# Expert weight rows dealt to partitions in runs of four, with transposes that read every fourth column

## The diff under test

Of each half of 512 rows, partition p now gets the four neighbouring rows 4p to 4p + 3 in place of rows p, 128 + p, 256 + p and 384 + p. So chunk j of a half holds the rows j, j + 4, j + 8 and so on, and the transposes that make the stationary operands read every fourth column from column j, in place of 128 neighbouring columns. The products, the slots and the sizes of the transfers are the same.

```diff
                 cs = slice(4 * half, 4 * half + 4)
                 sp_.dma_start(wslot[slot][:, cs, :], mats[t][0, bass.ds(e, 1), 512 * half:512 * half + 512, :]
-                              .rearrange("a (c p) n -> p (a c) n", p=P)).then_inc(signal_sem, 16)
+                              .rearrange("a (p c) n -> p (a c) n", p=P)).then_inc(signal_sem, 16)
...
-                    mm = turn(ps[3][:, P * j:P * j + P], Xg[:, P * j:P * j + P])
+                    mm = turn(ps[3][:, P * j:P * j + P], Xg[:, j:512:4])
                 mm.then_inc(sem("x_turned"), 1)
...
-                    mm = turn(ps[3][:, P * j:P * j + P], a_sb[:, P * j:P * j + P])
+                    mm = turn(ps[3][:, P * j:P * j + P], a_sb[:, j:512:4])
                 mm.then_inc(sem("act_turned"), 1)
```

## The computation

```python
def expert_block(args):
    e, toks = args
    xb = h[toks].astype(F32)
    gt = xb @ p['w_gate'][e] + p['b_gate'][e]
    up = xb @ p['w_up'][e] + p['b_up'][e]
    gt = jnp.minimum(gt, SWIGLU_LIMIT)
    up = jnp.clip(up, -SWIGLU_LIMIT, SWIGLU_LIMIT)
    glu = gt * jax.nn.sigmoid(gt * SWIGLU_ALPHA)
    return ((up + 1.0) * glu) @ p['w_down'][e] + p['b_down'][e]
```

## Baseline

| | |
|---|---|
| time, median of 3 runs | 1438.26 us (1431.89 to 1451.55) |
| span of the profiled execution | 1438.6 us |
| TensorE matmul busy | 1346.5 us (94%) |
| TensorE weight load busy | 571.9 us (40%) |
| VectorE busy | 449.5 us (31%) |
| ScalarE busy | 228.3 us (16%) |
| moved by DMA | 453.52 MB in 126,775 packets, mean 315 GB/s |
| granted TensorE clock | 0.7 to 0.9 or more of full speed in each fortieth of the span |

### Its profile

One profiled execution on the slowest core, in us unless ns is written; L12 is line 12 of the kernel. 1 busy time (PEld: TensorE's weight loads), 2 busy tenths in 40 slices (PEclk: granted clock), 3 DMA queues, 4 the chain that ended last, 5 costly groups with the idle time before them and its releaser, 6 DMA issues.

```text
span 1438.6 us, 16339 instructions
## 1 busy us (share of the span) xinstructions
PE 1346.5 (94%) x6529; PEld 571.9 (40%) x6530; DVE 449.5 (31%) x882; ACT 228.3 (16%) x448; POOL 72.8 (5%) x90
## 2 busy tenths in 40 slices
PE   5999998989999999999999999999999999999995
PEld 3778798762233333333333323333333333233332
DVE  2439466671322222222222222222222222222226
ACT  3253222121011111111111111111111111111113
POOL 5000164110000000000000000000000000000000
PEclk9999899979899999999999999999999999999998
DMA  9866120487889899999999999999989999999950
GB/s 326 262 235 230 59 86 37 161 333 286 328 350 375 351 365 376 375 374 375 375 375 374 373 376 373 374 375 374 366 351 369 376 374 375 376 373 374 378 215 31
DMA packets 126775, 453.52 MB, mean 315 GB/s; under 512 B 6575, under 2 KB 8323, under 8 KB 126220
## 3 DMA queue, kind: packets, MB, share of 16 engines
q1 hardware_dynamic: 123888, 449.64, 80.0%
q10 hardware_dynamic: 2844, 3.28, 0.7%
HBM read 449.38 MB, written 3.52 MB: 315 GB/s over the span
## 4 chain that ended last, share of the span: by engine, by line
PE 85%; DVE 8%; ACT 3%; issue 2%; DVEq 1%; DMA 0%; SPq 0%; ACTq 0%
PE ps L2062 47%; PE ps L2039 6%; PE ps L1603 6%; PE ps L2055 5%; PE ps L2114 4%; PE ps L1554 3%; DVE mem L1443 3%; PE ps L1716 3%; PE ps L2119 2%; PE ps L1574 2%; DVE mem L939 2%; ACT mem L847 1%; DVE mem L1425 1%; ACT mem L861 1%; PE ps L1863 1%
## 5 line engine op out<-in xcount | busy, mean ns | idle before, releaser
L2062 PE MATMUL ps<-mem 128*64 128x512 f32 x3072 | 685.6, 599 | 0.0
L2062 PEld LDWEIGHTS ps<-mem 128*64 128x64 f32 x3072 | 213.2, 138 | 446.4 <-issue 446.3
L1421 DVE TENSOR_SCALAR mem<-ps 128x512 f32<-128x512 f32 x32 | 22.1, 692 | 576.3 <-PE ps L2062 576.3
L2114 PE MATMUL ps<-mem 128*128 128x512 f32 x256 | 127.2, 618 | 27.0 <-DVE mem L1443 26.0
L1554 PE MATMUL ps<-mem 128*128 128x128 f32 (+5 forms) x567 | 89.0, 284 | 20.1 <-ACT mem L861 12.6
L1443 DVE SCALAR_TENSOR_TENSOR mem<-ps,mem 128x512 f32<-128x512 f32 x128 | 93.0, 747 | 30.5 <-PE ps L2114 29.8
L2039 PE MATMUL ps<-mem 128*64 128x512 f32 (+1 forms) x384 | 94.1, 607 | 0.9 <-ACT mem L841 0.9
L847 ACT ACTIVATE mem<-ps 128x512 f32<-128x512 f32 x32 | 19.1, 598 | 475.4 <-PE ps L2039 475.4
L1554 PEld LDWEIGHTS ps<-mem 128*128 128x128 f32 (+5 forms) x567 | 64.2, 142 | 65.1 <-issue 59.7
L1425 DVE TENSOR_SCALAR mem<-ps 128x512 f32<-128x512 f32 x32 | 22.1, 692 | 208.0 <-PE ps L2062 208.0
L2114 PEld LDWEIGHTS ps<-mem 128*128 128x128 f32 x256 | 43.1, 188 | 107.8 <-DVE mem L1443 62.3
(11 more groups left out here) (271 smaller groups left out, 794.0 us busy)
## 6 DMA issues: line engine op xcount, KB each, us to landing
mem<-in_w_gate_dram SPq DMA_DIRECT2D x64, 2048.0 KB, 8.9
mem<-in_w_up_dram SPq DMA_DIRECT2D x64, 2048.0 KB, 11.2
mem<-in_w_down_dram SPq DMA_DIRECT2D x64, 2048.0 KB, 13.4
mem<-in_w_ada_dram SPq DMA_DIRECT2D x12, 2048.0 KB, 9.8
mem<-in_w_in_dram SPq DMA_DIRECT2D x5, 2048.0 KB, 11.4
mem<-in_w_out_dram SPq DMA_DIRECT2D x1, 4096.0 KB, 13.1
x_scratch<-mem SPq DMA_DIRECT2D x1, 1056.0 KB, 21.8
mem<-x_scratch SPq DMA_DIRECT2D x1, 1056.0 KB, 5.0
```

Source lines behind the costliest of these rows:

```text
L2062: mm = pe.matmul(bank_[64 * h:64 * h + 64, :], lhsT[:, s0:s0 + 64], w[:, k, 512 * h:512 * h + 512], start=(bias is None and k == 0), stop= ...
L2114: pe.matmul(ps[6 + k % 2][:, :], PTz[h][:, P * t:P * t + P], o_sb[:, :], start=True, stop=True)\
```

## A guess before measuring

TensorE was taken to set the pace over the 32 experts. On 1,438 us, 0 us from the transfers and about half of 6 us for stepped loads gave 1,441 us, 8 in 10 between 1,431 and 1,464 us.

## On the chip

Run time went up by 0.7%.

The changed kernel takes 1448.45 us (median of 20 runs, 1442.44 to 1462.71); the kernel before took 1440.4 us in 20 runs beside it (1430.56 to 1451.55). The ratio is 1.007, with a 95% interval from 1.0039 to 1.0102, that is 10 us, from 6 to 15 (the two medians alone differ by 8 us): a small loss, clear of the noise and inside 2%. Runs over 1.5% above the fastest of the same kernel count in the medians but not in ratios and intervals; only the last experiment has any, six of 23 runs of the kernel before. The span of the profiled execution is 1440.6 us, 1438.6 us before.

A forecast was written before the change was run, and what follows sets the result against it.

The forecast's parts named there:

- Cheaper transfers bring nothing: Weight stream of the 32 experts: transfers need less engine time or land sooner, but TensorE never waits for weights; 0 us.
- Half of the loads' extra time: Two stepped transpose sets per expert: a quarter more load time, 0.1 us twice, times 32, 6 us; about half taken.
- The rival that would have made it slower: Stepped transpose loads take twice as long, unhidden: 27 us, 1,465 us; two and a half times, 1,479 us; slower chance 0.10.

The follow-up runs named there:

- the last experiment: Three placement-tile transposes done twice to fill TensorE's wait, in the changed kernel and in the kernel before: 1446.38 us (ratio 1.0043) and 1442.52 us (1.0044).

## Afterwards

### Why the prediction was right, and where it was not

The forecast was a change within 2%, at 1,441 us, between 1,431 and 1,464. The time is 1448.45 us beside 1440.4 us of the kernel before. The time lies in that range and within 2%, but the forecast growth was 3 us and the measured one is 8 by the medians and 10 by the ratio: the sum was too small, and a range 33 us wide held the time all the same.

**The main cause of the loss is the stepped load of the transposes' stationary operand.** With only the transposes made to read every fourth column, the kernel lost as much as with the whole change (ratio 1.0066, interval 1.0028 to 1.0105); with only the weight rows loaded in longer runs it lost nothing (1.0011, interval 0.9978 to 1.0044). A stepped load takes 209 ns where a load of neighbouring columns takes 140. An expert takes 33.99 us where it took 33.81, and 0.18 x 32 = 5.8 us.

**Cheaper transfers bring nothing: right.** The prediction argued that TensorE never waits for a weight and that the transfer queue waits for TensorE. After the change the DMA engines are busy 0.89 of a stretch in place of 0.94, and TensorE's waits are the same 22.5 and 10.6 us. The saved time became idle time of the DMA engines. The queue's longer wait for TensorE, 964.8 us where it was 953.7, is another matter: with only the longer runs it was 956.0 us, with only the stepped transposes 962.8, so it grew mostly because the experts became longer.

**Half of the loads' extra time was taken into the sum: the step that failed.** The prediction allowed 0.1 us in each of an expert's two sets of four stepped transposes, 6 us in all, if a quarter more load time showed, and took about half of that. Four loads went from 0.42 to 0.56 us, a third more, and the matmuls hid a part of it: four transposes went from 0.63 to 0.72 us, 0.09 us in each of the two sets. With only the gathered rows' set stepped, an expert took 33.91 us, half of the growth, so the activation's set let the other half through: ScalarE's copy of it, which had followed another copy of ScalarE, now waits for the transposes. The prediction gave no reason for halving and had itself seen little slack there. The term is 5.8 us in place of 3.

**The clock had no term.** The loss is 8 us by the medians and 10 by the ratio (6 to 15), and the loads explain 5.8, which lies at the interval's lower end. In the changed kernel's profile one expert took 35.70 us: the granted clock was 0.50 (1.2 GHz) for some 3.5 us right behind the transposes, after TensorE's busy share had fallen to 1.13 of 2 us and, in the transposes, to 1.59 of 2 us. The Trainium skill (TensorE: Matmul & The Clock Gate, Part 1) says that TensorE's clock is gated to one of two levels by how busy the engine has been; the 0.50 of this stretch agrees with the lower one. Such a fall costs 1.7 us. The expert ahead of it was busy 1.14 and 1.59 of 2 us in the same places and kept the full clock, so what sets a fall off is not shown.

With only the transposes stepped three of the later 29 experts had such a fall, and with a step of two columns three; the kernel before, the longer runs alone and the kernel with only one set stepped showed none among theirs. By these three profiles, seven falls in all, an estimate is 2.3 falls or 4 us per execution, and 5.8 + 4 is the 10 us of the ratio.

The mean clock of the runs goes the same way: 0.977 for the changed kernel, 0.979 with only the transposes stepped and 0.977 at a step of two, beside 0.982 with only the longer runs and 0.981 for the kernel before. Where the mean clock is the same, 0.978 to 0.980, the changed kernel's seven runs have a median of 1446.3 us and thirteen runs of the kernel before one of 1439.8, so 6.5 us are left. None of this is an experiment on the clock. The one that was made, filling TensorE's wait between the transposes with repeated work, took the falls out of the profile and brought the mean clock of the changed kernel's runs to 0.981, but the times of that pair (1446.38 us with the step, 1442.52 us without) spread too widely to say how much of the loss is the clock's.

**The rival that would have made it slower** held that every stepped read is a fresh access and that loads take twice as long and nothing hides it, 27 us or more. A stepped load takes 1.5 times as long, four in a row a third longer, and the matmuls hid a part of that. The Trainium skill (SBUF — State Buffer, the note on cachelines under the ports) says that accesses to the same 16-byte line run at full bandwidth and that at least two per line are needed for it. For these loads the measurement differs: with every second column, two reads to a line, a group of loads averaged 195 ns, with every fourth column 197 ns, with neighbouring columns 140 ns. Both steps that were tried cost the same, and the measurement decides. Why a stepped load takes longer is not shown.

### What to carry to other kernels

Longer runs per partition make transfers cheaper for the DMA engines, but that is worth time only where somebody waits for a transfer; look first at who waits for whom between the queue and the engine. If a layout is paid for with stepped operands elsewhere, price those on the engine that sets the pace: here 0.09 us per four transposes, twice per expert, was paid for a saving that nothing needed. Where single runs vary by 1%, compare the length of one repeated unit in the two traces before comparing spans.

### What the runs showed of the hardware

- LDWEIGHTS of 128 float32 columns for an expert's transposes: 140 ns for neighbouring columns, 209 ns at a step of four and 207 ns at a step of two (medians over the transposes' line). Four in a row took 0.42 us, 0.56 us at a step of four and 0.55 us at a step of two. The 140 ns holds for these transposes alone: in the kernel before, loads of the same shape for the scatter and for the input projections, also of neighbouring columns, took 189 and 190 ns (medians).
- Weight transfers of 2 MB in runs of 16 KB left the DMA engines busy 0.88 to 0.91 of the time at 368 to 377 GB/s, in runs of 4 KB 0.93 to 0.95 at 369 to 372 GB/s, while TensorE set the pace.
- TensorE's granted clock can fall to 0.50 for some 3.5 us inside a stream in which TensorE is busy 96% of the time, and only in single experts of otherwise equal ones: in 7 of 87 experts over the three profiles of kernels with both sets stepped and no filling, in none of 145 over the other five profiles.
- The time at which the experts began varied from 324.9 to 341.1 us over the eight profiles, with the same instructions ahead of them.
